# Projection in 2048-token chunks with two buffers of normalized hidden tiles, the next chunk's normalization placed between passes

**Profiler page.** One profiled execution on the slowest core, in us unless ns is written; L12 is line 12 of the kernel. 1 busy time (PEld: TensorE's weight loads), 2 busy tenths in 40 slices (PEclk: granted clock), 3 DMA queues, 4 the chain that ended last, 5 costly groups with the idle time before them and its releaser, 6 DMA issues.

```text
span 10667.2 us, 150414 instructions; the slowest of 8 cores (10589.6 to 10667.2 us)
## 1 busy us (share of the span) xinstructions
PE 6616.9 (62%) x53024; PEld 4096.4 (38%) x53024; DVE 3496.8 (33%) x5666; ACT 3805.8 (36%) x6360; POOL 1396.3 (13%) x1073
## 2 busy tenths in 40 slices
PE   5377647657666647655553766576576666476555
PEld 1122222237555535541211222222375555355422
DVE  4332243210254532223443422432103445322243
ACT  4423343323222117760044333433332222277600
POOL 1011101110011101002210111011001111110122
PEclk6577878775555558777755987788655555587777
DMA  3311121124322231116633111211342222311266
GB/s 105 115 52 40 38 91 56 36 86 123 90 53 57 48 103 35 35 53 207 211 111 123 58 36 48 87 53 34 96 125 77 57 57 53 97 35 35 89 195 199
DMA packets 791396, 879.88 MB, mean 82 GB/s; under 512 B 183488, under 2 KB 659524, under 8 KB 779396
## 3 DMA queue, kind: packets, MB, share of 16 engines
q1 hardware_dynamic: 486280, 533.35, 17.8%
q10 hardware_dynamic: 304384, 336.92, 9.5%
HBM read 533.27 MB, written 336.86 MB: 82 GB/s over the span
## 4 chain that ended last, share of the span: by engine, by line
PE 40%; DVE 17%; ACT 13%; issue 11%; DMA 8%; POOL 7%; SPq 2%; ACTq 1%; DVEq 1%; POOLq 0%
PE psz L697 7%; PE psq L737 6%; PE psU L514 5%; PE psP L996 3%; POOL qnb L749 3%; PE psS L850 2%; PE psS L853 2%; PE psY L594 2%; PE psY L596 2%; DVE Yr L576 2%; DMA KD<-Ko 2%; ACT A_sb L372 2%; PE psO L868 2%; ACT L372 2%; DVE R L707 2%
## 5 line engine op out<-in xcount | busy, mean ns | idle before, releaser
L514 PE MATMUL psU<-A_sb,cGr 128*128 128x32 bf16 x8320 | 1051.8, 239 | 464.1 <-DVE t L578 387.3
L697 PE MATMUL psz<-hT,wh 128*128 128x512 bf16 x4608 | 1095.6, 394 | 380.3 <-ACT wh L692 187.4
L737 PE MATMUL psq<-wA,hT 128*128 128x512 bf16 x4096 | 1164.0, 454 | 0.0
L850 PE MATMUL psS<-QT,KT 128*128 128x256 bf16 x2544 | 753.7, 323 | 544.6 <-ACT Pt L372 385.8
L514 PE MATMUL psU<-A_sb,cGin 128*128 128x32 bf16 x4160 | 997.6, 240 | 0.0
L514 PE MATMUL psU<-A_sb,cGi 128*128 128x32 bf16 x4160 | 997.2, 240 | 0.0
L514 PEld LDWEIGHTS psU<-A_sb,cGr 128*128 128x128 bf16 x8320 | 787.3, 125 | 512.0 <-issue 511.9
L697 PEld LDWEIGHTS psz<-hT,wh 128*128 128x128 bf16 x4608 | 427.0, 104 | 1049.5 <-issue 784.6
L372 ACT ACTIVATE Pt<-psS 128x512 bf16<-128x512 f32 (+1 forms) x1504 | 696.4, 538 | 271.1 <-PE psS L853 260.0
L737 PEld LDWEIGHTS psq<-wA,hT 128*128 128x128 bf16 x4096 | 468.9, 116 | 643.7 <-issue 353.4
L853 PE MATMUL psS<-bint,ident 128*128 128x256 bf16 x2240 | 646.6, 317 | 0.0
(11 more groups left out here) (118 smaller groups left out, 11930.8 us busy)
## 6 DMA issues: line engine op xcount, KB each, us to landing
xt<-x SPq DMA_DIRECT2D x132, 512.0 KB, 4.0
Ks<-KD SPq DMA_DIRECT2D x32, 2080.0 KB, 9.1
KD<-Ko ACTq DMA_DIRECT2D x256, 256.0 KB, 2.1
xto<-x SPq DMA_DIRECT2D x32, 2048.0 KB, 15.3
wst<-w_in SPq DMA_DIRECT2D x96, 512.0 KB, 4.8
kfD<-kf ACTq DMA_DIRECT2D x256, 128.0 KB, 1.7
yD<-Yo ACTq DMA_DIRECT2D x32, 1024.0 KB, 7.8
yt<-yD SPq DMA_DIRECT2D x32, 1024.0 KB, 15.5
```

Of the source, the lines that this page charges most:

```text
L514: P.op("pe", lambda e, q=q, kk=kk, o=o, lt=lt, rh=rh, st=st, k1=k1: e.matmul(psU[q][:, kk, o, :], lhsT=lt[:, k1, :], rhs=rh, start=st, sto ...
L697: P.op("pe", lambda e, pq=pq, k=k, wq=wq, o0=o0, wd=wd: e.matmul(psz[pq][:, 0:wd + 2], lhsT=wh[wq][:, k, :], rhs=hT[:, k, o0:o0 + wd + 2], ...
L737: P.op("pe", lambda e, m=m, k=k, tok=tok: e.matmul(psq[m][:], lhsT=hT[:, k, tok], rhs=wA[:, k, m * 512:(m + 1) * 512], start=(k == 0), sto ...
L850: P.op("pe", lambda e, so=so, hp=hp, c=c, q=q: e.matmul(so, lhsT=KT[:, hp, c * 128:(c + 1) * 128], rhs=QT[q][:, hp, :, :], start=True, sto ...
```

**Old kernel.**

| | us |
|---|---|
| time before, median of 2 runs | 10699.18 (10636.35 to 10762.01) |
| profiled execution | 10668.71, span 10667.2 on its slowest core |
| PE busy | 6616.9 (62%) |
| VectorE busy | 3496.8 (33%) |
| ScalarE busy | 3805.8 (36%) |
| GpSimd busy | 1396.3 (13%) |

**Reference program.**

```python
def encoder_layer(x, ...):
    h = rmsnorm(x, norm_g)                       # (L, 1024)
    z = h @ w_in                                 # (1024 -> 4096)
    hy_in, hy_gate, att_qkv, att_gate = split(z) # 1536, 512, 1536, 512
    hy_in = short_conv(hy_in, conv_w, conv_b)    # 3 taps along the tokens
    x0, x1, vv = split(hy_in, 3)
    y_hy = x0 * long_conv(x1 * vv, hyena_filter(...), hy_bias)
    y_hy = rmsnorm(y_hy, on_hy) * silu(hy_gate)
    q, k = rmsnorm(q per head, qn_g), rmsnorm(k per head, kn_g)
    y_att = rmsnorm(neighbourhood_attention(q, k, v, rpb), on_att) * silu(att_gate)
    return x + concat([y_hy, y_att]) @ w_out
```

**Patch.** The segment of 4096 tokens becomes four chunks of 2048 (`SS`), each with the same 16 Hyena passes and then 16 attention tiles. `hT` becomes a pair of buffers of half the size. The first chunk is normalized as before; for every later one a pump executes 8 generator steps (two tiles in rotation, 7 steps a tile) after each Hyena pass of the chunk before, and what is left before the attention tiles. The edge columns come from the other buffer or from one extra normalized tile. A pass now has 4 blocks of 510 columns and a rest of 8.

```diff
+    def make_pump(gens, width):
+        st = {"gens": list(gens), "active": [], "nxt": 0}
+
+        def pump(n):
+            done = 0
+            while done < n and (st["nxt"] < len(st["gens"]) or st["active"]):
+                if st["nxt"] < len(st["gens"]) and len(st["active"]) < width:
+                    st["active"].append(st["gens"][st["nxt"]])
+                    st["nxt"] += 1
+                for g in list(st["active"]):
+                    try:
+                        next(g)
+                    except StopIteration:
+                        st["active"].remove(g)
+                    done += 1
+        return pump
...
-        hT = P.sb("hT", [128, 8, SEG + 2], BF16); bhT = Buf()
+        SS = 2048
+        NSUB = T // SS
+        hTr = [P.sb("hT", [128, 8, SS + 2], BF16) for _ in range(2)]; bhTr = [Buf(), Buf()]
...
-        R = [P.sb("R", [128, SEG], F32) for _ in range(2)]
+        R = [P.sb("R", [128, SS], F32) for _ in range(2)]
-        Rb = [P.sb("Rb", [128, SEG], BF16) for _ in range(2)]; bRb = [Buf(), Buf()]
+        Rb = [P.sb("Rb", [128, SS], BF16) for _ in range(2)]; bRb = [Buf(), Buf()]
...
-        blocks = [(o, min(510, SEG - o)) for o in range(0, SEG, 510)]
+        blocks = [(o, min(510, SS - o)) for o in range(0, SS, 510)]
         wcnt = {"i": 0}
-        for s in range(2):
-            base = s * SEG
-            run_pipelined([norm_tile(base + t * 128, hT[:, :, 1 + t * 128:1 + (t + 1) * 128], bhT, "w" if t == 0 else "pw")
-                           for t in range(32)], 2)
...
+        def norm_gens(s):
+            hq = s % 2
+            base = s * SS
+            hTc, bhc = hTr[hq], bhTr[hq]
+            gens = [norm_tile(base + t * 128, hTc[:, :, 1 + t * 128:1 + (t + 1) * 128], bhc, "w" if t == 0 else "pw") for t in range(SS // 128)]
...
+            gens.append(gaps())
+            return gens
+
+        pump = make_pump(norm_gens(0), 2)
+        pump(10 ** 9)
+        for s in range(NSUB):
+            base = s * SS
+            hT, bhT = hTr[s % 2], bhTr[s % 2]
+            pump = make_pump(norm_gens(s + 1), 2) if s + 1 < NSUB else (lambda n: None)
             for j in (range(4) if 'hy' in build.parts else ()):
...
                     elif kind == "g":
                         P.dma(SQ, gD[rows, colsl], Rb[1][:], r=[bRb[1]], pw=[bD["gD"]])
-            for t in (range(32) if 'att' in build.parts else ()):
-                tg = s * 32 + t
+                    pump(8)
+            pump(10 ** 9)
+            for t in (range(16) if 'att' in build.parts else ()):
+                tg = s * 16 + t
```

More of the change, by code:

```diff
@@ new lines, in norm_gens, with gaps @@
+        def norm_gens(s):
[3 more added lines that the diff above has]
+            gens = [norm_tile(base + t * 128, hTc[:, :, 1 + t * 128:1 + (t + 1) * 128], bhc, "w" if t == 0 else "pw") for t in range(SS // 128)]
+            def gaps():
+                if base == 0:
+                    P.op("pool", lambda e: e.memset(hTc[:, :, 0:1], 0.0), pw=[bhc])
+                elif base == SEG:
+                    P.op("dve", lambda e: e.tensor_scalar(out=hTc[:, :, 0:1], in0=hTr[1 - hq][:, :, SS:SS + 1], scalar1=mflag[:, 0:1], scalar2=None,
+                                                          op0=ALU.mult), r=[bhTr[1 - hq], b_mflag], pw=[bhc])
+                else:
+                    P.op("dve", lambda e: e.tensor_copy(out=hTc[:, :, 0:1], in_=hTr[1 - hq][:, :, SS:SS + 1]), r=[bhTr[1 - hq]], pw=[bhc])
+                yield
+                if base + SS == T:
+                    P.op("pool", lambda e: e.memset(hTc[:, :, SS + 1:SS + 2], 0.0), pw=[bhc])
+                else:
+                    yield from norm_tile(base + SS, edge[:], bedge, "w")
+                    if base + SS == SEG:
+                        P.op("dve", lambda e: e.tensor_scalar(out=hTc[:, :, SS + 1:SS + 2], in0=edge[:, :, 0:1], scalar1=mflag[:, 0:1], scalar2=None,
+                                                              op0=ALU.mult), r=[bedge, b_mflag], pw=[bhc])
+                    else:
+                        P.op("dve", lambda e: e.tensor_copy(out=hTc[:, :, SS + 1:SS + 2], in_=edge[:, :, 0:1]), r=[bedge], pw=[bhc])
+                yield
+            gens.append(gaps())
+            return gens
@@ L696, in stage_proj @@
                         for k in range(8):
-                            P.op("pe", lambda e, pq=pq, k=k, wq=wq, o0=o0, wd=wd: e.matmul(
+                            P.op("pe", lambda e, pq=pq, k=k, wq=wq, o0=o0, wd=wd, hT=hT: e.matmul(
                                 psz[pq][:, 0:wd + 2], lhsT=wh[wq][:, k, :], rhs=hT[:, k, o0:o0 + wd + 2], start=(k == 0), stop=(k == 7)),
@@ L722, in stage_proj @@
                     rows = slice(j * 128, (j + 1) * 128)
-                    colsl = slice(base, base + SEG)
+                    colsl = slice(base, base + SS)
                     if kind == "vv":
@@ L736, in stage_proj @@
                     for k in range(8):
-                        P.op("pe", lambda e, m=m, k=k, tok=tok: e.matmul(psq[m][:], lhsT=hT[:, k, tok], rhs=wA[:, k, m * 512:(m + 1) * 512],
+                        P.op("pe", lambda e, m=m, k=k, tok=tok, hT=hT: e.matmul(psq[m][:], lhsT=hT[:, k, tok], rhs=wA[:, k, m * 512:(m + 1) * 512],
                                                                         start=(k == 0), stop=(k == 7)),
```

**Estimate beforehand.** Projection passes were taken as paced by a chain, not TensorE throughput, with a stop at each pass's end. Halving +169 and normalization +15 us a layer, doubled, gave +368 on about 10,680: 11,050 us, range 10,850 to 11,230; slower by over 2% 0.82.

**Outcome.** New time over old: 1.0291, so slower.

The changed kernel took 11,000.31 us (median of 11 runs, 10,968.03 to 11,036.1) against 10,692.33 us before (10 runs): ratio 1.0291, 95% interval 1.026 to 1.0322. It is slower by 2.9%, about 310 us; 11,050 was forecast.

A forecast was written before the change was run, and what follows sets the result against it.

The forecast's parts named there:

- 169 us a layer: Projection passes: halving the segment doubles weight reloads, rests and stops; 21 us more per set, times 8 sets, about +169 us.
- The other way: Normalization wholly hidden under existing pauses, a doubled stop costing only 2.3 us after a g pass: -260 us, 10,420 us.
- the expected gain: Normalization standing alone, 136 + 138 us a layer: 17 of 66 tiles stay exposed, at most 204 us come off.
- +15 us a layer: Normalization moved between passes: net change per layer between -65 and +50 us, likeliest +15.
- the steps' price: Pump steps precede the next weight copy in ScalarE's order: 2.5 us a tile, or 4.1 for the whole rotation.
- 1.14 tiles on each of 48 stops: Between passes: the normalization load per stop, costing 137 to 225 us over the 48 stops.
- 2.9 to 4.7: Stops between passes: us added to each of 48 stops by the normalization steps, at 1.14 tiles a stop.
- Table changes: ScalarE switching between Sqrt and Silu tables: an estimated 1.3 us each, adding up to 30 us.
- The set of four passes: Projection passes before the change: one set takes 98.9 us; two half-length sets take 120, so 21 us more.
- forecast of +368: Whole kernel: 2 x (169 + 15) us for halving and normalization, on about 10,680 us, giving 11,050 us.

**Why the prediction was right.**

**The main cause.** The kernel is slower because the passes were halved. A pass is one 128-column weight slice over a segment of 4096 or a chunk of 2048 tokens; at its end TensorE stops until the next slice is copied and the last, short block of columns (the rest) is out of the way. The stop does not get cheaper when the pass gets shorter, and there are twice as many of them. With the 2048-token chunks alone, and the normalization as a block ahead of each chunk, the kernel took 11,024.5 us (ratio 1.0303 to the kernel before); with steps of the normalization between the passes 11,000.3 (1.0291). Without any steps between passes two chunks take 2 x 218 us where one segment took 357.6, 78 us more or 4.9 us for each added pass; that is 157 us a layer and 314 in both, against about 310 measured. The forecast had 169 us a layer, by taking four blocks off each pass and leaving the stop whole. That step was right. The other way, in which an added stop costs only a weight wait of 2.3 us and the normalization hides wholly, is refuted in both parts.

**What a stop is made of.** In the trace, two chunks against one segment show 56 us more of waits ended by the weight copy (2 x 51.8 against 47.4), 28 us more TensorE time for the passes' matmuls (2 x 146.4 against 264.3), and 5 us less of waits for PSUM buffers. But a wait's name is not its price. With the weights' load and copy moved one pass early, a chunk without steps fell from 218 to 188.5 us, 1.8 us a pass, though 51.8 us of wait had carried the copy's name: the waits for the PSUM buffers rose from 23.5 to 47.8 us. And the rest block of 8 columns, worth 0.9 us a pass when it was left out (and with it the last 8 columns of each chunk) with the copy in its old place, was worth 2.0 us with the early copy. Together both are 3.9 us of a 13.6 us pass. In the long segments the early copy took off 26 us (357.6 to 331), so that 46 us a segment of the halving's 78 do not hang on the copy. Of these 46, 16 added rests at 2.0 us would be 33 if a rest costs the same in a long pass, which was not measured there; the remaining 13 stay without an experiment of their own.

**Where the expected gain went.** The change takes 176 us a layer of normalization off the stretches where it stood alone, and 17 us off the attention stretches, and puts 200 us between the passes. The prediction put +15 us a layer on it (-65 to +50); it was +7. In the changed kernel a tile costs 4.0 us between the passes (68 us for 17 tiles); in a block it costs 4.1 us (69 us). So nothing was gained by the overlap: each engine executes in program order, and all steps stand between passes, where the Hyena work has already run out. The Trainium skill says of ScalarE and VectorE in "Perfetto Trace Analysis", section "Tensor Engine Instruction (MATMUL, LD_WEIGHTS)", that they are strict FIFOs, and of TensorE that it can only pull weight loads ahead; the chain of this trace agrees, with 7.4 us from the rest block's first VectorE step to the next pass's first matmul at a stop with steps, where 0.7 us is enough without. The place between the passes is not all of it: with the weight copy one pass early, steps at the same place cost 51 us a chunk where the block costs 73, and the kernel with the steps took 10,660 us, the one with the blocks 10,789.

**A point that the prediction had wrong in part.** It put the steps' price on ScalarE's order, in front of the weight copy, at 2.5 us a tile (ScalarE's own work) to 4.1 (the whole rotation). The wait that ends with the weight copy is the same with and without steps, 53.9 and 51.8 us a chunk. What the steps add is on TensorE: 47.6 us of waits of the transposes for VectorE and for the copy out of their single PSUM buffer, 15.4 us of transposes, and 7.3 us for slower Hyena matmuls. Moving the weight copy early made the steps cheaper, 51 us a chunk instead of 68, but the transposes' waits stayed at 47.9 us. So ScalarE's order in front of the copy was about a quarter of the price (17 of 68 us). The whole came to 4.0 us a tile, next to the top of the forecast's span, where nothing overlaps. The forecast also counted 1.14 tiles on each of 48 stops, 55 tiles, where 50 came (17, 17 and 16). The price of 4.25 us a stop (68/16) fell inside its 2.9 to 4.7 because that span reached up to no overlap at all, not because the path was named rightly.

**Table changes.** In the three chunks with steps ScalarE loaded a table 7, 8 and 8 times for the changes between square root and Silu, 1.28 us each, 29.5 us a layer; the forecast had up to 30. The Trainium skill gives 1283 ns between functions of different sets ("ScalarE activation tables: per-element evaluation and per-set limits", section "What a function is on this engine"); the trace has 1283 ns. This is ScalarE's time; how much of it TensorE waited for was not measured by itself.

**The base of the sum.** The set of four passes that the forecast rested on, 98.9 us, was 11% longer than the usual one of 89.4, as it lay in a segment with a clock of 0.75. The difference between two short sets and a long one still came out almost the same (21 forecast, 19.5 measured). It is the set less twice its full blocks, and both were read from the same slow stretch, so that their errors nearly cancelled; that was luck. On core 3, whose clock was the same before and after, the spans differ by 331 us; the forecast of +368 was 37 us higher, 24 from the halving (2 x 12), 15 from the normalization, less 2 us outside the projection. The medians of all runs differ by 308 us.

**What to carry to other kernels.**

Before a loop is cut into shorter pieces, price the end of a piece: here 4.9 us for each added pass, for the wait for the weights, the small rest block and the refill, which no larger overlap paid back. Work that is put between two pieces for overlap can take its full time (4.0 us a tile against 4.1 in a block), since each engine reaches it when the piece's work has run out; how much it takes depends on what stands behind it in each engine's order (51 us a chunk against 73 once the weight copy had been moved). Steps placed within a pass, block by block, may overlap better; no run tried it, nor a second PSUM buffer for the transposes. And a weight copy that stands last in an engine's order can be issued one pass early with the buffers that are already there: 1.4% on the kernel before (interval 0.7 to 2.0), 3.3% on the changed one.

**What the runs showed of the hardware.**

The granted clock followed the stops. Over a chunk with steps it was 0.77, without steps 0.87, with the weight copy one pass early and without the rest block 0.97 (core 3). In the chunk with steps the first 8 matmuls of every pass took 2.9 to 3.6 us; without steps they took 1.89 us in three of the 16 passes, each after TensorE had been idle for 2.3 us, but 2.5 to 2.8 us after idle times of 1.8 us, so the length of the stop alone does not tell the clock. In the chunk without steps and rests, where TensorE is idle for 0.05 to 1.1 us between passes, 15 of 16 took 1.89 us. The Hyena matmuls of a chunk needed 153.7 us of TensorE at the first of these clocks and 146.4 at the second, so that in TensorE's own time the clock was worth only some 7 us a chunk, where the two chunks differ by 68. The exception was a whole segment at 0.75 in the kernel before (393 us against 357.6), on two cores of one die in one execution; why it came then is open.
